# Delta rule in a hybrid decoder: order of the decay operations, input of the solved values, and the paces of the gates

### What is the reference?

```python
def step(S, inp):
    qi, ki, vi, gi, bi = inp
    G = jnp.cumsum(gi, -1)
    decay = jnp.exp(jnp.where(tri_incl, G[..., :, None] - G[..., None, :], -jnp.inf))
    kb = ki * bi[..., None]
    M = jnp.einsum('bhid,bhjd->bhij', kb, ki) * decay * tri_strict
    T = lax.linalg.triangular_solve(eye + M, jnp.broadcast_to(eye, M.shape),
                                    left_side=True, lower=True, unit_diagonal=True)
    eG = jnp.exp(G)[..., None]
    u = T @ (vi * bi[..., None])
    w = T @ (kb * eG)
    v_new = u - w @ S
    attn = jnp.einsum('bhid,bhjd->bhij', qi, ki) * decay
    o = (qi * eG) @ S + attn @ v_new
    g_last = G[..., -1]
    S = S * jnp.exp(g_last)[..., None, None] + jnp.einsum(
        'bhcd,bhce->bhde', ki * jnp.exp(g_last[..., None] - G)[..., None], v_new)
    return S, o
```

### What does the change do?

Four things are changed. (1) The paces of the gates of half a go from seven times 2 to 2, 2, 3, 3, 2, 4, 2. In `DeltaGates.tensor` the first sums (line 1118) are the third step, the fourth is empty, the first spread of factors (line 1133) is the fifth, the second sums the sixth, the second spread the seventh. (2) VectorE makes the differences and `rest` as soon as ScalarE has copied the columns, before `beg` and without waiting for the exponentials; ScalarE waits for `rest` before its first exponential and then does all five in a row. (3) `beg` carries a minus sign. (4) The input of the solved values, one multiply and one subtract of 128x512, becomes one operation per head, four of 128x128, and the wait between the two is gone.

```diff
@@ DeltaGates.__init__
-        self.paces = [2] * 7 if half is FIRST else [8, 6, 6, 4, 8, 4, 6, 4, 4]
+        self.paces = [2, 2, 3, 3, 2, 4, 2] if half is FIRST else [8, 6, 6, 4, 8, 4, 6, 4, 4]
@@ Delta.scalar
             a(self.cols[:], cols, ACT.Copy).then_inc(*did("cols"))
+            act.wait_ge(V.sem, V.at(b, "rest"))
             a(self.ecols[:], cols, ACT.Exp).then_inc(*did("ecols"))
             a(self.qeg[:], c.ps[:, 4:8, 0:P], ACT.Exp).then_inc(*did("egb"))
             a(self.bb[:], c.ps[:, 4:8, P:2 * P], ACT.Exp).then_inc(*did("bb"))
-            act.wait_ge(V.sem, V.at(b, "diff"))
             a(self.dec[:], self.dec[:], ACT.Exp).then_inc(*did("dec"))
-            act.wait_ge(V.sem, V.at(b, "rest"))
             a(self.rest[:], self.rest[:], ACT.Exp).then_inc(*did("rest"))
@@ Delta.vector
-            dve.wait_ge(S.sem, S.at(b, "ecols"))
-            v.tensor_tensor(self.beg[:], self.ecols[:, 0:HEADS], self.ecols[:, HEADS:2 * HEADS], ALU.mult
-                            ).then_inc(*did("beg"))
-            dve.wait_ge(S.sem, S.at(b, "bb"))
+            dve.wait_ge(S.sem, S.at(b, "cols"))
             for h in range(HEADS):
                 last = v.scalar_tensor_tensor(out=self.dec[:, h], in0=c.ps[:, 4 + h, 0:P], scalar=self.cols[:, h:h + 1],
                                               in1=c.causal[:], op0=ALU.subtract, op1=ALU.add)
             last.then_inc(*did("diff"))
+            v.tensor_tensor(self.rest[:], c.ps[:, 4:8, P - 1], self.cols[:, 0:HEADS], ALU.subtract).then_inc(*did("rest"))
+            dve.wait_ge(S.sem, S.at(b, "ecols"))
+            v.scalar_tensor_tensor(out=self.beg[:], in0=self.ecols[:, 0:HEADS], scalar=-1.0,
+                                   in1=self.ecols[:, HEADS:2 * HEADS], op0=ALU.mult, op1=ALU.mult).then_inc(*did("beg"))
+            dve.wait_ge(S.sem, S.at(b, "egb"))
             v.tensor_copy(self.el[:], self.qeg[:, :, P - 1]).then_inc(*did("el"))
-            v.tensor_tensor(self.rest[:], c.ps[:, 4:8, P - 1], self.cols[:, 0:HEADS], ALU.subtract).then_inc(*did("rest"))
...
-            v.tensor_tensor(self.past[:], A, per_head(self.beg[:]), ALU.mult).then_inc(*did("past"))
-            dve.wait_ge(at.sem, at.at(b, "past"))
-            v.tensor_tensor(self.vb[:], self.vb[:], self.past[:], ALU.subtract).then_inc(*did("left"))
+            for h in range(HEADS):
+                last = v.scalar_tensor_tensor(out=self.vb[:, h], in0=A[:, h], scalar=self.beg[:, h:h + 1],
+                                              in1=self.vb[:, h], op0=ALU.mult, op1=ALU.add)
+            last.then_inc(*did("left"))
```

More of the change, by code:

```diff
@@ L1276, in __init__ @@
                          + " x5 diagonal x6 v o")
-        self.V = c.marks("delta_by_vector", "beg diff el rest decb mt blocks part0 t0 n0 parts att kdc vb "
-                         + " ".join(f"inv{n}" if n != 3 else "qeg inv3" for n in range(1, TOP)) + " first0 first1 t5 t6 past left s")
+        self.V = c.marks("delta_by_vector", "diff rest beg el decb mt blocks part0 t0 n0 parts att kdc vb "
+                         + " ".join(f"inv{n}" if n != 3 else "qeg inv3" for n in range(1, TOP)) + " first0 first1 t5 t6 left s")
         self.cleared = c.sem(f"delta_{half.name}_cleared")
```

### Where does the old version spend its time?

One profiled execution on the slowest core, in us unless ns is written; L12 is line 12 of the kernel. 1 busy time (PEld: TensorE's weight loads), 2 busy tenths in 40 slices (PEclk: granted clock), 3 DMA queues, 4 the chain that ended last, 5 costly groups with the idle time before them and its releaser, 6 DMA issues.

```text
span 2597.7 us, 49434 instructions
## 1 busy us (share of the span) xinstructions
PE 2554.1 (98%) x21576; PEld 2242.5 (86%) x21576; DVE 1380.5 (53%) x2119; ACT 1002.1 (39%) x1504; POOL 276.8 (11%) x287
## 2 busy tenths in 40 slices
PE   8999999999999999999999999999999999999998
PEld 6678897777778778899999999987877789999998
DVE  5656656555375674465644355466455445433444
ACT  4334265423254451443333242344244234422332
POOL 0210003000000120242200020132101002000001
PEclk9999999999999999999999999999999999999999
DMA  7535343222342343222233334322264434333332
GB/s 230 155 99 180 92 131 88 69 66 74 102 117 66 115 142 98 81 70 79 74 90 90 90 115 125 90 74 77 71 185 115 125 95 122 90 90 91 97 90 82
DMA packets 435487, 268.43 MB, mean 103 GB/s; under 512 B 12550, under 2 KB 421629, under 8 KB 434752
## 3 DMA queue, kind: packets, MB, share of 16 engines
q1 hardware_dynamic: 435272, 265.27, 35.2%
HBM read 232.91 MB, written 33.16 MB: 102 GB/s over the span
## 4 chain that ended last, share of the span: by engine, by line
PE 92%; DVE 4%; ACT 2%; issue 1%; DMA 1%; SPq 0%; POOL 0%; DVEq 0%; ACTq 0%; POOLq 0%
PE ps L650 80%; PE ps L1312 1%; PE ps L2647 1%; PE ps L2663 1%; PE ps L2662 1%; PE ps L2666 1%; PE ps L1858 1%; DVE w_lo L564 1%; PE ps L1875 1%; PE ps L1847 0%; PE ps L1405 0%; ACT w_hi L540 0%; PE ps L1381 0%; DMA ds_states<-state_dn 0%; PE ps L1407 0%
## 5 line engine op out<-in xcount | busy, mean ns | idle before, releaser
L540 ACT ACTIVATE w_hi<-w_raw 128x1024 fp32r<-128x1024 f32 x384 | 406.8, 1059 | 1140.3 <-PE ps L650 1127.7
L650 PE MATMUL ps<-act_hi,w_hi 128*128 128x260 f32 (+1 forms) x2688 | 740.0, 329 | 2.4 <-DVE act_lo L826 1.1
L650 PE MATMUL ps<-act_hi,w_lo 128*128 128x260 f32 (+1 forms) x2688 | 715.3, 320 | 0.0
L650 PE MATMUL ps<-act_lo,w_hi 128*128 128x260 f32 (+1 forms) x2688 | 713.5, 320 | 0.0
L564 DVE TENSOR_TENSOR w_lo<-w_raw,w_hi 128x1024 fp32r<-128x1024 f32 x361 | 448.0, 1241 | 149.9 <-ACT w_hi L540 148.0
L650 PEld LDWEIGHTS ps<-act_hi,w_hi 128*128 128x128 f32 x2688 | 444.6, 188 | 58.9 <-issue 16.0
L650 PEld LDWEIGHTS ps<-act_hi,w_lo 128*128 128x128 f32 x2688 | 444.9, 188 | 40.5
L650 PEld LDWEIGHTS ps<-act_lo,w_hi 128*128 128x128 f32 x2688 | 444.8, 188 | 35.4 <-issue 1.0
L882 DVE TENSOR_TENSOR x<-x,ps 128x512 f32<-128x512 f32 (+1 forms) x160 | 110.4, 690 | 298.1 <-PE ps L650 297.7
L650 PE MATMUL ps<-op_hi_a,w_hi 128*128 128x512 f32 x640 | 261.2, 408 | 0.9 <-DVE op_lo_a L859 0.9
L650 PE MATMUL ps<-op_hi_b,w_hi 128*128 128x260 f32 x1280 | 260.5, 285 | 1.1 <-DVE w_lo L564 1.1
(11 more groups left out here) (582 smaller groups left out, 2462.3 us busy)
## 6 DMA issues: line engine op xcount, KB each, us to landing
w_raw<-mlp_w_up SPq DMA_DIRECT2D x128, 512.0 KB, 4.2
w_raw<-mlp_w_down SPq DMA_DIRECT2D x128, 512.0 KB, 3.9
w_raw<-gla_w_in SPq DMA_DIRECT2D x48, 512.0 KB, 3.9
w_raw<-even_w_in SPq DMA_DIRECT2D x44, 512.0 KB, 4.5
lo_store<-w_lo SPq DMA_DIRECT2D x23, 512.0 KB, 5.2
w_lo<-lo_store SPq DMA_DIRECT2D x23, 512.0 KB, 3.6
w_raw<-even_w_out SPq DMA_DIRECT2D x16, 512.0 KB, 4.2
w_raw<-gla_w_out SPq DMA_DIRECT2D x16, 512.0 KB, 4.0
```

Of the source, the lines that this page charges most:

```text
L540: c.nc.scalar.activation(c.w_hi[:, slot], c.w_raw[:, slot], ACT.Copy).then_inc(c.hi_done, 1)
L650: last = t.matmul(c.ps[:, bank + i, 0:half.width], w[:, slot, k, :], x[:, k, half.cols(i)], start=(k == 0 and n == 0), stop=(k == KT - 1 a ...
```

### What were the times without the change?

| what | value |
|---|---|
| time, median of 3 | 2603.18 us |
| time of the profiled execution | 2599.43 us |
| its span in the trace | 2597.7 us |
| TensorE matmul busy | 2554.1 us (98%) |
| VectorE / ScalarE / GpSimd busy | 1380.5 / 1002.1 / 276.8 us |
| share of TensorE in the chain that ended last | 92% |
| TensorE idle, 140 to 330 us (delta rule of the first half) | 11.4 us of 190 |
| TensorE idle, 100 to 140 us (mostly gates of the first half) | 6.8 us of 40 |
| TensorE idle, 700 to 2598 us | 14.9 us of 1898 |
| wide exponentials, lines 1430 and 1431, one operation (half a) | 0.599 and 0.610 us |
| differences, line 1490, one of four operations | 0.344 us |
| multiply and subtract, lines 1557 and 1559, one operation | 0.692 us each |
| TensorE before line 1133 (half b), waiting for VectorE | 0.9 us |

### What was predicted before the run?

TensorE, busy for 98% of the span, was taken as the bound, with only its waits to win: 2.8 + 0.7 + 0.9 - 0.7 = 3.7 us, from 2603.2 to 2599.5 us, 8 times in 10 between 2595 and 2604 us.

### Did it help?

The kernel needs nearly the same time, 0.36% more.

The kernel got slower. In the comparison on one chip it took 2611.33 us (median of 6, 2610.12 to 2613.07) against 2600.63 us before (median of 6, 2599.44 to 2603.39): 10.7 us more, ratio 1.0036 with a 95% interval of 1.0026 to 1.0046. The profiled execution took 2610.62 us, with a span of 2608.9 us against 2597.7 us.

A forecast was written before the change was run, and what follows sets the result against it.

The forecast's parts named there:

- the waits for the unit factors: Gates of half a: two more dense steps before each spread cut two waits of about 2.5 us by 1.4 us each, 2.8 us.
- the clock: Behind both gate waits of half a: the granted clock's dip may or may not come; 0.7 us of gain counted.
- the solved values: Delta rule of half a: four operations replace two and a handover, 0.2 to 0.3 us less per block, 0.9 us.
- the new order of differences and exponentials: Delta rule of half a: both stay in series, only swapped; counted as a net loss of 0.7 us.
- the mixers behind the gates begin four dense steps later, but most waits there are short: Everything behind half a's gates: the later start was given no term in the sum.
- The risk: Half a's four delta blocks: dense operations ahead of short ones add about 1 us each, ending at 2607 us; slower 0.06.
- a table load would stand behind the new wait for `rest`: Delta rule of half a, ScalarE: the load would not run beside VectorE; part of the net 0.7 us loss.
- the copies of the masks: Block 0 of half a: VectorE is busy with masks until 134.01 us, exponentials now come after; costs about 1.1 us.

### Why was the prediction wrong?

The forecast was 2599.5 us, 3.7 us faster, within 2595 to 2604 us; measured were 2611.33 us, 10.7 us more than before. The forecast added up four terms, all of half a's gates and delta rule: 2.8 us from the waits for the unit factors, 0.7 us from the clock, 0.9 us from the solved values, less 0.7 us for the new order of differences and exponentials. What comes behind the delta rule was put at nothing.

**Main cause: the four added dense steps displace all that follows, and that costs about 13.5 us.** The new paces of half a's gates sum to 18 in place of 14, so the window, the finish and all of half b start four dense steps later against the dense tiles. With the paces alone the kernel took 13.9 us more; with four steps added behind the delta rule of half a, and nothing else changed, 13.5 us more; with the whole change, but the four steps taken back in the delta rule ahead of the window, it took 6.5 us less than before. The edits alone, with the old paces, took 3.8 us less; 13.9 less 3.8 us is 10.1 us, near the 10.7 us of the whole change. The prediction's step "the mixers behind the gates begin four dense steps later, but most waits there are short" failed: the waits were short because ScalarE and VectorE had just done what TensorE needed, and in another place among the dense operations they had not. The risk was named, but looked for in the delta rule's blocks of half a, at 1 us each. There it cost little: with the new paces alone TensorE's waits for the exponentials grew by 0.9 us, all in the first block.

Against the kernel before, the trace of the changed kernel splits its 11.2 us of span into three parts (the first matmul of the window starts at 320.6 and 320.9 us, the first sums of half b's gates at 418.0 and 425.7 us; the four added steps are 2.8 us of work, which is given back behind half b): a gain of 2.5 us up to the window, a loss of 7.5 us in the window and the finish, and a loss of 6.2 us from the second gates on. With the four steps added behind the delta rule and nothing else, the same two parts lose 7.5 and 9.5 us.

The second ledger sets the changed kernel beside the same kernel with one step less after each delta block of half a, "back in line" (starts in us, of the first or last matmul of the line):

| mark on TensorE | back in line | changed | difference |
|---|---|---|---|
| first scores of the window, half a | 316.5 | 320.9 | 4.4 |
| sums of the finish, half a | 390.8 | 397.5 | 6.7 |
| spread of the finish, half a | 396.3 | 404.6 | 8.3 |
| first sums of the gates, half b | 413.9 | 425.7 | 11.8 |
| last spread of the gates, half b | 444.2 | 460.1 | 15.9 |
| last block of the delta rule, half b | 628.7 | 645.2 | 16.5 |
| spread of the finish, half b | 919.7 | 938.8 | 19.1 |
| sums of the next finish (offset gone) | 1285.7 | 1301.1 | 15.4 |

Down to the last row but one, 2.8 us of the difference are the four steps themselves (0.7 us each), which are only work done in another order. The rest grows by 11.5 us (4.4 to 15.9) between the window of half a and the gates of half b. Waits of 2.4, 1.6, 1.8 and 3.4 us lie there, and two stretches of 8 us with a mean granted clock of 0.79, each some 1.7 us lost if the slow part ran at 1.2 GHz: 12.6 us together, less 1.1 us of waits that the other kernel has there (0.9 and 0.2 us), is 11.5 us, by an estimate from these rows.

Such ledgers come from one execution of each kernel, and the clock makes them uncertain by a few us. Up to the end of the delta rule of half a, the kernel before and the one with four steps added behind it run the same instructions, and yet the second is some 2 us later there, with a mean granted clock of 0.79 at 228 to 236 and at 276 to 284 us where the first has 1.00.

**How an offset of four steps becomes a wait: the second gates.** ScalarE of the changed kernel, 414 to 440 us (start, duration, operation, idle before in brackets):

```profile
417.84 1.28 ACT L782 ACT_TABLE_LOAD   x1
419.13 1.94 ACT L782 ACTIVATE proj_b<-proj_b 128x2080 f32<-128x2080 f32 x1
421.10 1.28 ACT L1160 ACT_TABLE_LOAD   x1
422.39 0.64 ACT L1160 ACTIVATE gates_b_gate_tmp<-gates_b_gate_tmp 8x520 f32<-8x520 f32 x1
423.04 1.28 ACT L1162 ACT_TABLE_LOAD   x1
424.34 0.73 ACT L1162 ACTIVATE gates_b_gate_tmp<-gates_b_gate_tmp,ones 8x520 f32<-8x520 f32 x1
...
429.93 1.06 ACT L540 ACTIVATE w_hi<-w_raw 128x1024 fp32r<-128x1024 f32 x1 [2.78 <-PE ps L650]
433.58 0.63 ACT L706 ACTIVATE hidden<-x 128x512 f32<-128x512 f32 x1 [2.59 <-DVE x L882]
434.12 0.71 ACT L713 ACTIVATE act_hi<-x,vcols 128x512 fp32r<-128x512 f32 x1
434.73 0.67 ACT L1171 ACTIVATE gates_b_unit_factor<-ps,eps 128x520 f32<-128x520 f32 x1
435.42 1.28 ACT L1173 ACT_TABLE_LOAD   x1
436.71 0.64 ACT L1173 ACTIVATE gates_b_unit_factor<-gates_b_unit_factor 128x520 f32<-128x520 f32 x1
```

VectorE and TensorE of the same kernel and stretch:

```profile
428.22 1.54 DVE L1198 SCALAR_TENSOR_TENSOR gates_b_gate_in<-gates_b_gate_in,gates_b_gate_tmp 8x520 f32<-8x520 f32 x1
429.80 1.16 DVE L1201 TENSOR_SCALAR gates_b_gate_in<-gates_b_gate_in,gate_consts 8x520 f32<-8x520 f32 x1
430.99 1.97 DVE L1204 TENSOR_TENSOR_SCAN proj_b<-gates_b_chunk_mask,gates_b_gate_in 8x520 f32<-8x520 f32 x1
432.89 0.65 DVE L882 TENSOR_TENSOR x<-x,ps 128x512 f32<-128x512 f32 x1
...
437.40 1.15 PE L1133 MATMUL ps<-gates_b_unit_factor,ident 32*128 32x260 f32 x8 [3.37 <-ACT gates_b_unit_factor L1173]
```

And the two engines before, where TensorE did not wait for this factor:

```profile
413.56 0.62 ACT L1160 ACTIVATE gates_b_gate_tmp<-gates_b_gate_tmp 8x520 f32<-8x520 f32 x1
414.19 1.28 ACT L1162 ACT_TABLE_LOAD   x1
415.49 0.73 ACT L1162 ACTIVATE gates_b_gate_tmp<-gates_b_gate_tmp,ones 8x520 f32<-8x520 f32 x1
416.24 1.28 ACT L782 ACT_TABLE_LOAD   x1
...
417.49 1.23 DVE L1204 TENSOR_TENSOR_SCAN proj_b<-gates_b_chunk_mask,gates_b_gate_in 8x520 f32<-8x520 f32 x1
418.65 0.65 DVE L882 TENSOR_TENSOR x<-x,ps 128x512 f32<-128x512 f32 x1
```

Read the chain backwards. TensorE waits 3.37 us for a factor; its logarithm came right behind a dense square (line 706) that had waited 2.59 us for the dense residual (line 882) on VectorE, and that stood behind the gates' three small operations, 4.7 us from 428.22 to 432.89 without a gap. The dense tile of that residual seems to have ended some 3 us earlier: the split of line 540, which waits for the end of a dense tile, was released at 429.93 us. Before, the gates' exponential and logarithm were done ahead of the large silu (line 782), and the small operations, 2.4 us together, stood ahead of an earlier residual (418.65 us), whose square ScalarE reached without waiting. With the offset the silu comes first, then two table loads, and the small operations end up ahead of the next residual, which the factor's logarithm has to wait for.

**The gates of half a: the size of the wait was right, the rest not.** Two more dense steps before each spread were to take 1.4 us off each of the two waits; 5.1 us became 2.3 us, which is the forecast 2.8 us. But the wait before the second sums grew from 0.4 to 2.7 us. VectorE of the changed kernel (a dense split now stands ahead of the four scalings that the sums need):

```profile
119.24 1.41 DVE L564 TENSOR_TENSOR w_lo<-w_raw,w_hi 128x1024 fp32r<-128x1024 f32 x1
120.57 2.46 DVE L1212 SCALAR_TENSOR_TENSOR proj_a<-proj_a,ps 128x512 f32<-128x512 f32 x4
```

Before, the scalings started at 119.42 us and the split came behind them; and TensorE, at the lower clock, took until about 121.5 us over its own work, so that it hardly had to wait. The dip of the clock there (0.64 on average from 116 to 120 us) had cost little, because VectorE set the time. It is gone, and its 1.4 us came back as a wait. With its four extra dense steps (2.8 us of work) done, the delta rule began at 132.1 us against 131.7 us, so the gates gained 2.4 us net of what the forecast had put at 3.5 us. It is the same displacement on a small scale. The 0.7 us of the clock are not borne out either: the two dips of the gates went, but two new ones stand in the delta rule behind them (0.79 on average at 136 to 144 and at 200 to 208 us), and between 132 us and the window the changed kernel gained only 0.1 us.

**The differences: forecast as a loss of 0.7 us, measured as part of a gain.** The edits of the delta rule alone made the kernel 3.8 us faster (2.3 to 7.0 us by the interval); the forecast had them at 0.2 us (0.9 less 0.7). The step that failed is that a table load would stand behind the new wait for `rest`, and so not run beside VectorE. ScalarE and VectorE of the changed kernel in the last block of half a:

```profile
274.61 0.18 ACT L1428 ACTIVATE delta_a_cols<-ps 128x8 f32<-128x8 f32 x1 [1.52 <-PE ps L1328]
274.80 1.28 ACT L1430 ACT_TABLE_LOAD   x1
276.10 0.18 ACT L1430 ACTIVATE delta_a_exp_cols<-ps 128x8 f32<-128x8 f32 x1
...
274.82 1.13 DVE L1486 SCALAR_TENSOR_TENSOR delta_a_decay<-ps,delta_a_cols,causal 128x128 f32<-128x128 f32 x4 [0.58 <-ACT delta_a_cols L1428]
275.86 0.15 DVE L1489 TENSOR_TENSOR delta_a_chunk_rest<-ps,delta_a_cols 128x4 f32<-128x4 f32 x1
```

The load started at 274.80 us, before `rest` (line 1489) was made at 276.01 us, and ran beside the differences: from the start of the columns to the end of the last operation that TensorE waits for, this block took 2.64 us (274.61 to 277.25) against 3.94 us before (273.92 to 277.86). That concerns the two blocks of half a that load a table here; the other six blocks have no load. One load behind a wait, at 123.13 us in the trace before, had been taken as the rule for another. The trace before also held the other case, several times over, for instance with 1.96 us of waiting between the load and its activation:

```profile
290.31 1.28 ACT L782 ACT_TABLE_LOAD   x1
293.56 1.94 ACT L782 ACTIVATE proj_b<-proj_b 128x2080 f32<-128x2080 f32 x1 [1.96 <-DVE proj_b L947]
```

The records of the traces tell the two apart. Ahead of the load at 123.13 us stands a semaphore instruction of its own (line 1170, the first of two waits), and the load came behind it; at 274.80 and 290.31 us the wait is part of the activation, and the load went ahead.

With the edits alone TensorE's waits in the four blocks of half a were 1.60, 0.44, 0.42 and 0.74 us, against 0.65, 0.47, 1.82 and 1.83 us before: the two blocks with a load gain 2.5 us, a block without one next to nothing, and the first loses 0.95 us, near the 1.1 us forecast for the copies of the masks that now run ahead of the exponentials (in the changed kernel, where a dense split stands ahead of the copies too, its wait is 2.5 us).

**The solved values: right, and a little more.** 0.9 us were forecast for one operation per head, four in all, in place of two wide ones; the wait fell by 1.2 us, from 3.2 to 2.0 us.

The traces bear out 1.6 and 1.2 us of the edits' 3.8 us as waits of TensorE. The profiled executions lie 1.8 us apart in span: TensorE is idle 5.2 us less (38.4 against 43.6 us) and busy 3.4 us more for the same matmuls. Of the idle time, 1.4 us go at one wait near the end of the kernel (for `final_b_rows`, 1.7 to 0.3 us), far from the edits; what the rest of the median consists of is not settled.

### What carries over to other kernels?

Where every engine's order is fixed by a common weave, a pace is not a local setting: adding steps at one phase moves all later phases against the dense work, and here that cost 13.5 us, about five times the 2.8 us that the waits at hand gave back. Change the spacing inside a phase and take the same number of steps out again before the next phase; then read the waits of the phases that the diff does not touch. The test that settles it is cheap: the offset alone, and the whole change with the offset taken back.

### What did the runs show of the hardware?

- VectorE's small operations grew longer while GpSimd was at work. In the changed kernel lines 1198, 1201 and 1204 took 1.54, 1.16 and 1.97 us, with GpSimd busy for 4.00 of the 4 us from 428 to 432 us; before they took 0.69, 0.48 and 1.23 us, in a stretch with no work of GpSimd (416 to 420 us). That is 2.3 us in the middle of the chain above. The residual (line 882), with one operand in PSUM, took 0.65 us in both. The Trainium skill, "SBUF — State Buffer", section "Who interferes with whom", says that an operation of VectorE with two inputs in SBUF contends with a GpSimd operation that reads SBUF, and one with at most one such input, outside the two-port modes, does not; the durations of lines 1198, 1204 and 882 agree with it; line 1201 has one input in SBUF and grew too, which that rule allows only in a two-port mode, and no run here shows its mode or took GpSimd's work alone away.
- An activation table load of 1.28 us can start before the wait of the activation that needs it is over (274.80 us, 1.21 us ahead of the end of `rest`; 290.31 us in the kernel before, 3.25 us ahead of its activation). In the gates of the kernel before it started only after TensorE had released the engine (123.13 us), behind a semaphore instruction of its own. In the traces before and after, the loads with an idle engine just ahead of them and none behind are those of line 1171 behind such an instruction; no run changed a wait to try it.
- A dip of TensorE's granted clock costs little where another engine sets the time: with the one at 116 to 120 us gone (0.64 before, 1.00 after), the wait for VectorE grew from 0.4 to 2.7 us.
- The same instructions do not meet the same granted clock in each execution: the kernel before and the one with four steps added behind the delta rule of half a are identical up to there, and one execution had 1.00 at 228 to 236 and 276 to 284 us and the other 0.79 in both.
